# Moving transpose copies from VectorE to ScalarE in a stick-breaking attention, and its zero row to GpSimd

## The chip, the cores and the metric

The kernel is one program on one core of a Trainium2 chip. The metric is the time of one execution on the device, in microseconds (us), as the median over several runs. The engines are TensorE (PE; its weight loads are listed as PEld), VectorE (DVE), ScalarE (ACT), GpSimd (POOL) and SyncE (SP); transfers are issued by GpSimd and SyncE and carried by 16 DMA engines.

## The reference

Two transformer blocks with different mixers run one after the other over 1024 tokens of width 1024, in 32-bit floats. What matters here is one half of the second block's mixer:

```python
def stick_breaking_attention(q, k, v):
    ...
    def block(args):
        qb, blk = args
        z = jnp.einsum('bhqd,bhkd->bhqk', qb, kh).astype(jnp.float32) * (dh ** -0.5)
        q_pos = blk * QUERY_BLOCK + jnp.arange(QUERY_BLOCK)
        causal = key_pos[None, :] < q_pos[:, None]
        log_keep = jnp.where(causal, -jax.nn.softplus(z), 0.0)
        log_after = lax.cumsum(log_keep, axis=3, reverse=True) - log_keep
        w = jnp.where(causal, jnp.exp(jax.nn.log_sigmoid(z) + log_after), 0.0)
        return jnp.einsum('bhqk,bhkd->bhqd', w.astype(vh.dtype), vh)
```

There are 8 heads of 64 columns and query blocks of 128 rows. Beside it, `chunked_attention` (8 other heads, a softmax in a band of 9 chunks of 64) is the other half of the same mixer.

## The kernel before

The program is a sequence of stages; each engine has a function of its own for each stage, and runs its list in the order in which it is written. Semaphores (`mark`, `at`, `wait_ge`) tie the engines together. The stage of the change is `att2`, the second block's attention.

**Units.** `UNITS` lists 64 units (br, p, t): a pair of heads p and a block t of 128 queries. Units 0 to 31 (br 0) are the chunked attention, t from 0 to 7. Units 32 to 63 (br 1) are stick-breaking; within a pair t goes 6, 7, 4, 5, 2, 3, 0, 1. A unit of br 1 has (t + 1) blocks of 128 keys and two heads (hh 0 and 1).

**A unit of br 1, in words.** TensorE computes the scores of both heads and adds the mask by a matmul (`scores`, L3459 and L3468). ScalarE turns them into sigmoid(-z), the share of the stick that each key leaves (`exponents`, L3544). VectorE runs a product scan over them from the last key to the first (`left`, L3647): what is left of the stick. TensorE transposes that into PSUM banks 4 and 5 in turn, up to four blocks of 128 at a time (`turn`, L3480), and each such bank is copied to SBUF in the tile WT2. `turns_att2` says which engine copies: the entry's fifth field, "act" for ScalarE (L3555) or "dve" for VectorE (L3656). A unit with 1 or 2 blocks has one copy for both heads; with 3 or 4 blocks one for each head; with 5 or 6 blocks one more for both heads; with 7 or 8 two for each head. Then TensorE sums over values (`values_of`, L3500), once per two units. A weight is what is left before a key minus what is left after it; instead of subtracting in the weights, the kernel sums what is left against differences of neighbouring value rows.

**The difference work.** `steps(p)` on VectorE makes these differences once per pair of heads: `load_steps` (GpSimd, L3712) has loaded the values shifted by one row into `v_steps`, a slot of Sc2; its very first row must be zero (memset, L3632); then d = d - v (L3634) and v = v + s * d, s a column of 0 or 1 (L3636), both 1024 columns wide. `steps` is called for pair p in the step of the last but one unit of the pair before it.

**The order of the work.** In step u TensorE does the scores of unit u + 2, the transposes of turn entries 0 and 1 of unit u, half of the value sums of the group before, and the transposes of entries 2 and 3. ScalarE does, in this order: in even steps the high part of a finished output (`high`, L3571), the sigmoid of head 0 of unit u + 2, its copies among entries 0 and 1 of unit u, the sigmoid of head 1 of unit u + 2, its copies among entries 2 and 3. VectorE does: `steps` where it is due, in even steps the low part of a finished output (`low`, L3667, which frees the bank of the value sums in br 1), the scan of head 0 of unit u + 1, its copies among entries 0 and 1, the scan of head 1 of unit u + 1, its copies among entries 2 and 3. The scores of two units share a pair of banks per head: a unit of more than 512 keys uses both banks.

**GpSimd's queue in this stage** (`pool_att2`): the queries of a group of two units two groups ahead (L3704), and once per pair the keys (L3251), the values (L3252) and, from pair 4 of the eight on, the shifted values (L3712).

Of the kernel before, what the change touches and what calls it, by code (L numbers as in the profile page):

```python
# [9 lines left out]
ALU = mybir.AluOpType  # L10
# [449 lines left out]
def blk(i, n=128):  # L460
    return slice(i * n, (i + 1) * n)
# [2896 lines left out]
NU = len(UNITS)  # L3358
# [3 lines left out]
def span(br, t):  # L3362
    lo = max(0, t - 4) if br == 0 else 0
    return lo, (t + 1 - lo) * 128


def slot(u, hh):

    return (2 * u + hh) % NS


def score_at(u):

    return 512 * (u % 2) if span(UNITS[u][0], UNITS[u][2])[1] <= 512 else 0
# [7 lines left out]
def turns_att2():  # L3382

    out, n = [], 0
    for br, p, t in UNITS:
        m, unit = span(br, t)[1] // 128, []
        for c in range(0, m, 4):
            w = min(4, m - c)
            for heads in (((0, 1),) if w <= 2 else ((0,), (1,))):
                unit.append((heads, c, w, 4 + n % 2, "dve" if len(unit) % 2 else "act"))  # L3390
                n += 1
        out.append(unit)
    return out
# [11 lines left out]
def turned(k, u, x):  # L3405
    return (k.att2.dve if k.turns_att2[u][x][4] == "dve" else k.att2.act).at("turn", u, x)
# [9 lines left out]
def values_bank(g):  # L3416

    return 6 + g % 2 if g < NG // 2 else 6


def value_sums(g):

    br, p, t = UNITS[2 * g]
    if br:
        left, right = slice(0, 128), slice(128, 256)
        if t == 0:
            return [(0, left, True, True, True), (0, right, False, True, False), (1, right, True, False, True)]
        return ([(kb, slice(0, 256), False, kb == 0, False) for kb in range(t)]
                + [(t, left, True, False, True), (t, right, False, False, False), (t + 1, right, True, False, True)])
    kbs = range(max(0, t - 4), t + 2)  # L3430
    cols = {kb: slice(128 if kb > t else 0, 128 if kb == t - 4 else 256) for kb in kbs}
    order = [t] + [kb for kb in kbs if kb != t]
    return [(kb, cols[kb], True, kb == t, kb == order[-1]) for kb in order]


def v_steps(k, p):

    return k.Sc[:, 5 * (1 - p % 2), :].rearrange("p (t n) -> p t n", t=8)


def pe_att2(k, e, free):
    s, PS = k.att2, k.PS

    def claim(b):
        for x in free[b]:
            e.wait_ge(*x)

    def scores(u):
        br, p, t = UNITS[u]
        lo, n = span(br, t)  # L3450
        pn, g, at = 4 * br + p, u // 2, score_at(u)
        e.wait_ge(*k.in_pair[pn % 2].at(pn, 1))
        e.wait_ge(*k.in_q[g % 2].at(g))
        for a in range(0, n, 512):
            w = min(512, n - a)
            for hh in range(2):
                b, r = 2 * hh + (at + a) // 512, slice(64 * hh, 64 * hh + 64)
                claim(b)
                x = e.matmul(PS[:, b, 0:w], k.q2[r, g % 2, blk(t % 2)], k.k2[r, pn % 2, lo * 128 + a:lo * 128 + a + w],  # L3459
                             start=True, stop=br == 0 or a + w < n)  # L3460
                free[b] = [s.dve.at("max", u, hh) if br == 0 else s.act.at("keep", u, hh)]
                if br == 0 and a + w == n:
                    x.then_inc(*s.pe.mark("s", u, hh))
        if br:
            e.wait_ge(*k.proj2.act.at("mask"))
            c = at + n - 128
            for hh in range(2):
                e.matmul(PS[:, 2 * hh + c // 512, c % 512:c % 512 + 128], k.identr[:, :], k.maskr[:, :], start=False, stop=True).then_inc(*s.pe.mark("s", u, hh))  # L3468

    def turn(u, xs):  # L3470
        br, p, t = UNITS[u]
        for x in xs:
            if x >= len(k.turns_att2[u]):
                continue
            heads, c, w, b, eng = k.turns_att2[u][x]
            claim(b)
            for i, hh in enumerate(heads):
                e.wait_ge(*(s.act.at("exp", u, hh) if br == 0 else s.dve.at("left", u, hh)))
                for q in range(w):
                    y = e.transpose(PS[:, b, blk(w * i + q)], k.E2[:, slot(u, hh), blk(c + q)], k.ident[:, :])  # L3480
            y.then_inc(*s.pe.mark("turn", u, x))
            free[b] = [turned(k, u, x)]

    def values_of(g, half):
        br, p, t = UNITS[2 * g]
        pn, b = 4 * br + p, values_bank(g)
        sums = value_sums(g)
        m = len(sums) // 2
        if half == 0:
            for u in (2 * g, 2 * g + 1):  # L3490
                for x in range(len(k.turns_att2[u])):
                    e.wait_ge(*turned(k, u, x))
            if br:
                e.wait_ge(*s.dve.at("steps", p, 2))
            claim(b)
        for kb, cols, whole, first, last in sums[m:] if half else sums[:m]:
            v = k.v2[:, pn % 2] if whole else v_steps(k, p)
            for hh in range(2):
                r = slice(64 * hh, 64 * hh + 64)
                x = e.matmul(PS[r, b, cols], v[:, kb, r], k.WT2[:, g % 2, hh, kb, cols], start=first, stop=last, skip_group_check=True)  # L3500
        if half == 0:
            return
        free[b] = [s.dve.at("o", g) if br == 0 else s.dve.at("o_lo", g)]
        if br == 0:
            e.wait_ge(*s.dve.at("inv", 2 * g + 1))
            for i in range(2):
                for hh in range(2):
                    c = 2 * hh + i
                    x = e.matmul(PS[64 * hh:64 * hh + 64, b, blk(2 + i)], k.rr[:, g % 2, c:c + 1].to_broadcast([128, 64]), k.ident[:, :],
                                 start=True, stop=True, skip_group_check=True)  # L3510
        x.then_inc(*s.pe.mark("pv", g))

    scores(0)
    scores(1)
    for u in range(NU + 2):
        if u + 2 < NU:
            scores(u + 2)
        if u < NU:
            turn(u, (0, 1))
        if u >= 2:  # L3520
            values_of((u - 2) // 2, u % 2)
        if u < NU:
            turn(u, (2, 3))
    return free
# [74 lines left out]
def dve_att2(k, e):  # L3599
    s, PS, H = k.att2, k.PS, k.H  # L3600
# [26 lines left out]
    def steps(p):  # L3627

        v, d = k.v2[:, p % 2], v_steps(k, p)
        e.wait_ge(*k.in_pair[p % 2].at(4 + p, 1))  # L3630
        e.wait_ge(*k.in_steps[p % 2].at(p))
        e.memset(d[0:1, 0, :], 0.0).then_inc(*s.dve.mark("steps", p, 0))  # L3632
        e.wait_ge(*s.dve.at("steps", p, 0))
        e.tensor_tensor(d, d, v, ALU.subtract).then_inc(*s.dve.mark("steps", p, 1))  # L3634
        e.wait_ge(*s.dve.at("steps", p, 1))
        e.scalar_tensor_tensor(v, v, k.ident[:, 127:128], d, ALU.mult, ALU.add).then_inc(*s.dve.mark("steps", p, 2))  # L3636

    def left(u, hh):
        n, sl = span(1, UNITS[u][2])[1], slot(u, hh)
# [66 lines left out]

def load_steps(k, e, p):

    rows = k.d_v2.rearrange("b t p n -> (b t p) n")[1023:2047, blk(p)]
    if p == 1:  # L3710
        e.wait_ge(*k.att2.dve.at("max", NU // 2 - 1, 1))
    e.dma_start(v_steps(k, p), rows.rearrange("(t p) n -> p t n", p=128)).then_inc(*k.in_steps[p % 2].mark(p))  # L3712


def pool_att2(k, e):
    for u in range(NU + 2):
        if u % 2 == 0 and u // 2 + 2 < NG:
            load_queries(k, e, u // 2 + 2)
        if u == 2:
            load_pair(k, e, 1)  # L3720
        if u in (2, 4, 6):
            load_bias(k, e, u // 2)
        if u >= 10 and u % 8 == 2 and u // 8 + 1 < 8:
            load_pair(k, e, u // 8 + 1)
            if u // 8 + 1 >= 4:
                load_steps(k, e, u // 8 - 3)
# [176 lines left out]
def build(nc, A, OUT):  # L3903
    with ExitStack() as ctx:
# [148 lines left out]
        k.unit_hyena, k.unit_proj2, k.unit_branch = names.index("dfwd"), names.index("proj2"), names.index("br")  # L4053
        k.pairs_start, k.pairs_qkv, k.slots_qkv = pairs_start(), pairs_qkv(), slots_qkv()
        k.slots_proj2, k.turns_att2 = slots_proj2(), turns_att2()

        def at_qkv(q, h):
# [186 lines left out]
```

## Time and profile before

| | |
|---|---|
| median of 3 runs | 3166.64 us (3162.82 to 3170.88) |
| the profiled execution | 3170.88 us, span 3169.0 us, mean granted TensorE clock 0.984 |
| PE busy | 3066.7 us (97%) |
| PEld busy | 2415.3 us (76%) |
| DVE busy | 2284.9 us (72%) |
| ACT busy | 1259.5 us (40%) |
| POOL busy | 736.0 us (23%) |
| chain that ended last, by engine | PE 83%, DVE 11%, ACT 2%, issue 2%, DMA 2% |

The span is the time between the first and the last record of the profiled execution; times inside it are counted from its start. Busy shares are averages over a dozen stages. The att2 stage lies between about 2080 and 2321 us; its second half (br 1) begins at about 2185 us. Matmuls are pipelined and their ends are modelled, so "PE busy" doesn't mean a TensorE at its peak; an idle time of PE or PEld ahead of an instruction, and what ended it, tells more.

### The profile page before, as it was taken

How to read it: one execution, taken by the hardware profiler on the slowest of the kernel's cores; microseconds unless marked ns; L12 is line 12 of the kernel's file. 1: busy time of each engine (PE TensorE's matmuls, PEld its weight loads, DVE VectorE, ACT ScalarE, POOL GpSimd, SP SyncE). 2: the span in 40 equal slices, each digit the busy share in tenths (PEclk: the TensorE clock that was granted, in tenths of full speed). 3: DMA queues.
4: the chain of work that ended last, by engine and by line, in shares of the span. 5: the costliest groups of instructions: out<-in, count | busy, mean ns of one | idle time of the engine just before them, and what ended most of it. 6: DMA issues, size and time to landing. Idle time of an engine off the chain costs nothing.

```text
span 3169.0 us, 37593 instructions
## 1 busy us (share of the span) xinstructions
PE 3066.7 (97%) x14610; PEld 2415.3 (76%) x14610; DVE 2284.9 (72%) x3120; ACT 1259.5 (40%) x2036; POOL 736.0 (23%) x771
## 2 busy tenths in 40 slices
PE   7999999999999899999999999999999989999999
PEld 3577876777877788888877888866577867888787
DVE  6655456985747977778888666567844699999886
ACT  5431114771133433334454333366522344444443
POOL 1211101312111343321001344321123123333101
PEclk9999999999999999999999999999999999999999
DMA  6433352207634222227343335442133422222823
GB/s 225 160 121 134 139 211 107 87 1 252 241 128 153 96 87 80 87 94 279 109 130 121 95 119 177 174 155 63 56 108 112 148 87 81 86 87 72 299 88 112
DMA packets 118874, 408.96 MB, mean 129 GB/s; under 512 B 13768, under 2 KB 16392, under 8 KB 114218
## 3 DMA queue, kind: packets, MB, share of 16 engines
q1 hardware_dynamic: 65626, 200.42, 19.5%
q0 software_dynamic: 53072, 206.14, 18.2%
q8 instruction: 117, 1.92, 0.2%
q14 instruction: 59, 0.48, 0.0%
HBM read 323.60 MB, written 82.90 MB: 128 GB/s over the span
## 4 chain that ended last, share of the span: by engine, by line
PE 83%; DVE 11%; ACT 2%; issue 2%; DMA 2%; SPq 0%; POOL 0%; DVEq 0%; ACTq 0%; POOLq 0%
PE PS L455 23%; PE PS L457 23%; PE PS L456 23%; PE PS L1255 2%; PE PS L1295 2%; PE PS L3500 2%; PE PS L3480 2%; PE PS L3459 2%; DVE HL L411 2%; PE PS L1285 1%; DMA RAW<-in_w_whyp 1%; ACT HL L393 1%; DVE Xp L1110 1%; DVE H L750 0%; PE PS L3103 0%
## 5 line engine op out<-in xcount | busy, mean ns | idle before, releaser
L455 PE MATMUL PS<-H,HL 128*128 128x512 f32 x1920 | 761.7, 397 | 14.0 <-DVE H L3778 7.0
L456 PE MATMUL PS<-H,HL 128*128 128x512 f32 x1920 | 752.4, 392 | 0.0
L457 PE MATMUL PS<-H,HL 128*128 128x512 f32 x1920 | 752.1, 392 | 0.0
L393 ACT ACTIVATE HL<-RAW 128x512 fp32r<-128x512 f32 (+1 forms) x429 | 312.0, 728 | 614.8 <-PE PS L457 561.6
L411 DVE TENSOR_TENSOR HL<-RAW,HL 128x512 fp32r<-128x512 f32 (+1 forms) x429 | 402.7, 939 | 139.5 <-ACT HL L393 129.9
L455 PEld LDWEIGHTS PS<-H,HL 128*128 128x128 f32 x1920 | 363.7, 189 | 103.7 <-issue 18.9
L456 PEld LDWEIGHTS PS<-H,HL 128*128 128x128 f32 x1920 | 363.8, 189 | 76.8 <-issue 2.6
L457 PEld LDWEIGHTS PS<-H,HL 128*128 128x128 f32 x1920 | 363.3, 189 | 76.7
L455 PE MATMUL PS<-HT,HL 128*128 128x512 f32 x720 | 282.6, 393 | 17.9 <-DVE rows L2410 15.8
L456 PE MATMUL PS<-HT,HL 128*128 128x512 f32 x720 | 281.7, 391 | 0.0
L457 PE MATMUL PS<-HT,HL 128*128 128x512 f32 x720 | 281.5, 391 | 0.0
L393 ACT ACTIVATE HL<-SX 128x512 fp32r<-128x512 f32 x180 | 112.9, 629 | 248.0 <-PE PS L457 237.3
L455 PE MATMUL PS<-hsr,HL 128*128 128x512 f32 x464 | 182.1, 392 | 5.9 <-DVE hsr L2524 5.9
L457 PE MATMUL PS<-hsr,HL 128*128 128x512 f32 x464 | 181.5, 391 | 0.0
L456 PE MATMUL PS<-hsr,HL 128*128 128x512 f32 x464 | 181.4, 391 | 0.0
L455 PEld LDWEIGHTS PS<-HT,HL 128*128 128x128 f32 x720 | 136.1, 189 | 49.5 <-DVE HL L411 17.2
L457 PEld LDWEIGHTS PS<-HT,HL 128*128 128x128 f32 x720 | 136.1, 189 | 28.4
L456 PEld LDWEIGHTS PS<-HT,HL 128*128 128x128 f32 x720 | 136.2, 189 | 28.1
L411 DVE TENSOR_TENSOR HL<-SX,HL 128x512 fp32r<-128x512 f32 x180 | 133.1, 742 | 5.2 <-ACT HL L393 2.2
L328 POOL TENSOR_TENSOR SX<-RAW 128x512 f32<-128x512 f32 x56 | 75.6, 1350 | 244.9 <-DVE HL L411 198.0
L335 POOL TENSOR_TENSOR SX<-RAW,SX 128x512 f32<-128x512 f32 x56 | 106.5, 1902 | 92.7 <-DVE HL L411 92.7
L455 PEld LDWEIGHTS PS<-hsr,HL 128*128 128x128 f32 x464 | 87.6, 189 | 25.3 <-issue 6.9
(467 smaller groups left out, 5478.1 us busy)
## 6 DMA issues: line engine op xcount, KB each, us to landing
RAW<-in_w_up SPq DMA_DIRECT2D x100, 512.0 KB, 3.6
RAW<-in_w_down SPq DMA_DIRECT2D x82, 512.0 KB, 3.9
RAW<-in_w_proj SPq DMA_DIRECT2D x48, 512.0 KB, 3.6
scr_hid<-hidr POOLq DMA_DIRECT2D x36, 512.0 KB, 2.9
RAW<-in_w_wmodr SPq DMA_DIRECT2D x32, 512.0 KB, 4.4
HL<-in_w_dfwd POOLq DMA_DIRECT2D x16, 1024.0 KB, 7.1
HL<-in_w_dinv POOLq DMA_DIRECT2D x16, 1024.0 KB, 5.5
RAW<-in_w_wout SPq DMA_DIRECT2D x26, 512.0 KB, 4.5
```

Source lines behind the costliest of these rows:

```text
L328: e.tensor_tensor(SX[:, 0, :], b[:, 0:512], b[:, 512:1024], ALU.add).then_inc(*signal.mark(j, "s1"))
L335: e.tensor_tensor(SX[:, 2, :], a[:, 512:1024], SX[:, 1, :], ALU.subtract).then_inc(*signal.mark(j, "s4"))
L393: e.activation(part_slot(k, p)[0], src, ACT.Copy).then_inc(*k.high.mark(j, x))
L411: e.tensor_tensor(lo, part_source(k, j, x)[0], hi.bitcast(F32), ALU.subtract).then_inc(*k.low.mark(j, x))
L455: e.matmul(out, lh, rh, start=first, stop=False, skip_group_check=goes_on)
L456: e.matmul(out, lh, rl, start=False, stop=False, skip_group_check=goes_on)
L457: return e.matmul(out, ll, rh, start=False, stop=last, skip_group_check=goes_on)
L1255: x = e.matmul(k.PS[:, 3 * m + c, 0:b - a], k.q1[r, h % 2, blk(t)], k.k1[r, h % 2, a:b], start=True, stop=True)
L1295: x = e.matmul(PS[:, 7, 0:128], k.WT1[:, j % 2, kb, :], k.v1[:, j // 8 % 2, kb, :], start=(kb == 0), stop=(kb == 9))
L3459: x = e.matmul(PS[:, b, 0:w], k.q2[r, g % 2, blk(t % 2)], k.k2[r, pn % 2, lo * 128 + a:lo * 128 + a + w], start=True, stop=br == 0 or a + ...
L3480: y = e.transpose(PS[:, b, blk(w * i + q)], k.E2[:, slot(u, hh), blk(c + q)], k.ident[:, :])
L3500: x = e.matmul(PS[r, b, cols], v[:, kb, r], k.WT2[:, g % 2, hh, kb, cols], start=first, stop=last, skip_group_check=True)
```

## The change

Three things. In br 1 every copy of transposed blocks goes to ScalarE (br 0 keeps its split). The memset of the zero row moves from VectorE to GpSimd and ahead of the load, and the load is cut so that it doesn't write that row: 127 partitions (rows shifted within a block of 128), and one partition with 7 rows (the rows that cross from one block to the next). VectorE's `steps` waits for both loads and for GpSimd's memset, and has one instruction and one wait on itself less.

```diff
-                unit.append((heads, c, w, 4 + n % 2, "dve" if len(unit) % 2 else "act"))
+                unit.append((heads, c, w, 4 + n % 2, "dve" if br == 0 and len(unit) % 2 else "act"))
...
-                e.wait_ge(*s.dve.at("steps", p, 2))
+                e.wait_ge(*s.dve.at("steps", p, 1))
...
-        e.wait_ge(*k.in_steps[p % 2].at(p))
-        e.memset(d[0:1, 0, :], 0.0).then_inc(*s.dve.mark("steps", p, 0))
+        e.wait_ge(*k.in_steps[p % 2].at(p, 1))
+        e.wait_ge(*s.pool.at("first", p))
+        e.tensor_tensor(d, d, v, ALU.subtract).then_inc(*s.dve.mark("steps", p, 0))
         e.wait_ge(*s.dve.at("steps", p, 0))
-        e.tensor_tensor(d, d, v, ALU.subtract).then_inc(*s.dve.mark("steps", p, 1))
-        e.wait_ge(*s.dve.at("steps", p, 1))
-        e.scalar_tensor_tensor(v, v, k.ident[:, 127:128], d, ALU.mult, ALU.add).then_inc(*s.dve.mark("steps", p, 2))
+        e.scalar_tensor_tensor(v, v, k.ident[:, 127:128], d, ALU.mult, ALU.add).then_inc(*s.dve.mark("steps", p, 1))
...
-    rows = k.d_v2.rearrange("b t p n -> (b t p) n")[1023:2047, blk(p)]
+    s, d, src = k.att2, v_steps(k, p), k.d_v2[1][:, :, blk(p)].rearrange("t p n -> p t n")
     if p == 1:
-        e.wait_ge(*k.att2.dve.at("max", NU // 2 - 1, 1))
-    e.dma_start(v_steps(k, p), rows.rearrange("(t p) n -> p t n", p=128)).then_inc(*k.in_steps[p % 2].mark(p))
+        e.wait_ge(*s.dve.at("max", NU // 2 - 1, 1))
+    at = k.in_steps[p % 2]
+    e.memset(d[0:1, 0, :], 0.0).then_inc(*s.pool.mark("first", p))
+    e.dma_start(d[1:128], src[0:127]).then_inc(*at.mark(p, 0))
+    e.dma_start(d[0:1, 1:8], src[127:128, 0:7]).then_inc(*at.mark(p, 1))
```

## Rows read from the trace of the kernel before

**Rows 1.** Windows: one pair's stretch; window, its length, busy us per engine, clock, DMA.

```profile
2249.70:2282.40 32.70, 31.83 (x236) 19.89 (x234) 28.93 (x32) 16.79 (x33) 4.50 (x7) 1.00 0.21 66
```

**Rows 2.** The chain of waits in order of time: start, us, what.

```profile
2217.91 1.24 DVE Sc L3634
...
2250.53 1.24 DVE Sc L3634
...
2283.14 1.24 DVE Sc L3634
```

**Rows 3.** Who waited for whom, PEld over three pairs: us in total, times, longest.

```profile
PEld PS L3500 <- DVE H L3667: 3.1, 6, 0.8
...
PEld PS L3480 <- DVE WT L3656: 1.8, 6, 0.4
```

**Rows 4.** Groups by form, one pair: shapes xcount, busy us, mean ns, idle before.

```profile
L3555 ACT ACTIVATE WT<-PS 128x512 f32<-128x512 f32 x8 | 4.8, 595 | 1.8 <-PE PS L3480 1.6
L3656 DVE COPY WT<-PS 128x512 f32<-128x512 f32 x7 | 4.7, 676 | 1.4 <-PE PS L3480 1.4
...
L3544 ACT ACTIVATE E<-PS 128x640 f32<-128x640 f32 x2 | 1.4, 709 | 1.4 <-PE PS L3468 1.4
...
L3656 DVE COPY WT<-PS 128x384 f32<-128x384 f32 x2 | 1.1, 532 | 0.0
L3555 ACT ACTIVATE WT<-PS 128x384 f32<-128x384 f32 x2 | 1.0, 490 | 0.2
...
L3632 DVE MEMSET Sc<- 1x128 f32 x1 | 0.2, 165 | 0.0
```

**Rows 5.** Timeline of the same pair: start, us, engine, line, instruction [idle before].

```profile
2249.35 0.69 DVE L3656 COPY WT<-PS 128x512 f32<-128x512 f32 x1 [0.50 <-PE PS L3480]
...
2249.95 0.41 DVE L3647 TENSOR_TENSOR_SCAN E<-E,PS 128x128 f32<-128x128 f32 x1
...
2250.59 0.38 ACT L3571 ACTIVATE H<-PS 128x256 fp32r<-128x256 f32 x1 [0.82 <-PE PS L3500]
...
2252.99 0.42 DVE L3667 TENSOR_TENSOR H<-PS,H 128x256 fp32r<-128x256 f32 x1
...
2253.46 1.08 PE L3500 MATMUL PS<-WT,Sc 128*64 128x256 f32 x8 [0.60 <-DVE H L3667]
...
2261.59 0.59 ACT L3555 ACTIVATE WT<-PS 128x512 f32<-128x512 f32 x1
...
2262.07 0.71 ACT L3544 ACTIVATE E<-PS 128x640 f32<-128x640 f32 x1
...
2263.34 1.56 PE L3459 MATMUL PS<-k,q 64*128 64x512 f32 x8
...
2266.72 0.82 ACT L3544 ACTIVATE E<-PS 128x768 f32<-128x768 f32 x1
...
2267.48 0.42 PEld L3480 LDWEIGHTS PS<-ident,E 128*128 128x128 f32 x4 [0.18 <-DVE WT L3656]
...
2268.07 0.92 PE L3459 MATMUL PS<-k,q 64*128 64x384 f32 x4
```

**Rows 6.** DMA issues by line: count, KB each, median us from issue to landing.

```profile
Sc<-scr_v POOLq DMA_DIRECT2D x4, 512.0 KB, 6.5
...
scr_rq<-rq POOLq DMA_DIRECT2D x4, 16.0 KB, 1.7
```

**Rows 7.** Timeline of GpSimd's queue around one load of shifted values.

```profile
2268.52 0.89 POOL L3712 DMA_DIRECT2D Sc<-scr_v  x1
2274.24 0.56 POOL L3704 DMA_DIRECT2D q<-scr_qk  x1 [4.83 <-PE PS L3468]
```

**Rows 8.** Windows: 2 us while these loads run; the last two are DMA share, GB/s.

```profile
2270.00:2272.00 2.00, 2.00 (x19) 1.07 (x17) 2.00 (x3) 0.83 (x2) 0.00 (x0) 1.00 0.88 254
```

**Rows 9.** Groups of GpSimd by form: its memset in the whole span.

```profile
L1521 POOL MEMSET power<- 128x2 f32 x1 | 0.1, 119 | 0.0
```

## The prediction

> **What bounds the kernel now.** I read the page first: TensorE is busy 97% of the span and carries 83% of the chain that ended last, so this kernel is paid for in tensor time, and an edit to another engine is worth only the stretches in which the tensor engine waits for that engine. The edit sits in the second attention, in its second half (stick-breaking, units 32 to 63), four head pairs of eight units. Then I read the busy time of one pair's stretch [rows 1]: TensorE 31.8 of 32.7 us at full granted clock (2.4 GHz), VectorE 28.9, ScalarE 16.8, GpSimd 4.5. The chain of waits [rows 2] shows the difference work for the block differences (L3634) on the chain three times, at 2217.91, 2250.53 and 2283.14; the pairs repeat each other 32.6 us apart, so one pair read closely stands for all. Third, who TensorE's weight loads waited for over these three pairs [rows 3]: 3.1 us for VectorE's L3667, 1.8 us for VectorE's copies L3656. The reader should see how small that is: 4.9 us of waits that VectorE ends, although VectorE is 88% busy.
>
> **The copies that move.** Of each pair's turn copies, VectorE has the odd ones. Counted from the table: units of 3 and of 4 to 6 blocks have one, units of 7 and 8 have two; that is 6 of 512 columns and 2 of 384 per pair, 32 in all. On VectorE they are 6 x 0.676 + 2 x 0.532 = 5.1 us a pair; on ScalarE the same forms take 6 x 0.595 + 2 x 0.490 = 4.6 us [rows 4]. So VectorE goes to about 23.6 us of 32.7 and ScalarE to about 21.4: neither is full. What counts is where in the order the copies come.
>
> *Ahead of the difference work.* In unit t=3 VectorE waits 0.50 us for the transposes of its copy, copies (2249.35), and only then does the last scan of 128 columns (2249.95), the memset, and the two 1024-column operations; L3667 starts at 2252.99 and TensorE's sums, which need its bank, wait 0.60 us for it until 2253.46 [rows 5]. Without the copy VectorE is ahead by 0.50 + 0.60 = 1.10 us (the scan's input is older). Without the memset it gains 0.165 us of work [rows 4], 0.2 us with the gap behind it. Together 1.3 us, more than the 0.60 us that TensorE waits. What is late next? L3667 also needs ScalarE's L3571, which starts at 2250.59, 2.4 us before it; it is not late even if ScalarE's extra copy pushes it by 0.5. So TensorE gets the whole 0.60 us here.
>
> *In the large units.* ScalarE does, per unit: sigmoid of head 0 of the unit two ahead, first copy, sigmoid of head 1, third copy. The second copy now stands between the first copy and the second sigmoid, and queued behind it are that sigmoid and, behind this, TensorE's scores of the next unit when both need the same banks. ScalarE's pitch for a copy is 2262.07 - 2261.59 = 0.48 us. The sigmoid of 640 columns begins at 2262.07 and takes 0.709 [rows 4], done at 2262.78; the scores that need its bank begin at 2263.34: 0.56 us of cover against 0.48. One unit later the sigmoid at 2266.72 takes 0.82, done 2267.54, against scores at 2268.07: 0.53 of cover [rows 5]. So the moved copies are hidden by a hair, while the release of the banks that TensorE turns into (0.18 us of wait at 2267.48) comes from ScalarE at about the same moment as from VectorE now. I charge 0.15 us over these two places, the hand-over to TensorE that the bare durations leave out, and so carry 0.45 of the 0.60 us through. If that cover were gone, each copy would cost its 0.48. In the small units TensorE waits neither for VectorE's copies nor for the sigmoids, so I take zero there.
>
> *How often.* The difference work of pair 0 falls into the change-over from the first half, where other waits rule, and the last pair has none behind it. Three passages: 3 x 0.45 = 1.35 us. Bounds: the gain can't exceed what VectorE makes TensorE wait, 4.9 us [rows 3]. The loss from the order on ScalarE can't exceed all 32 copies laid on the path, 24 x 0.595 + 8 x 0.490 = 18.2 us. I choose near the gain's end since the rows show cover for each copy that has something behind it.
>
> **The load that is split.** Removed: one transfer of 128 partitions x 8 rows of 512 bytes per pair. Added, on GpSimd: a memset of 1 x 128, a transfer of 127 partitions x 8 rows, one of 1 partition x 7 rows. The nearest memset on GpSimd, 128 x 2, took 0.119 us [rows 9]; VectorE's of this very row takes 0.165 [rows 4]. Issuing costs 0.89 us now [rows 7]; the second transfer adds at least the 0.55 of a short issue and at most another 0.89. GpSimd has nothing else to do until the query load of 2274.24, for which it waits 4.83 us [rows 7], so under 2 us more costs nothing. What else is queued there (the query loads and the next pair's keys) waits for TensorE, not for the queue. Landing now takes 6.5 us [rows 6] and the difference work begins 14.6 us after the issue in the copy at 2268.52 (to 2283.14 [rows 2]), 13.3 us once VectorE is 1.3 us ahead. Cover: 6.8 us. The extra wait of VectorE on GpSimd's memset ends 13 us before it is asked for. Price zero, as long as 127 partitions travel as 128 do.
>
> **The sum.** Profiled span 3169.0 and execution 3170.9 (1.9 us lie around the span); minus 1.35 gives 3169.5. The median of the three runs is 4.2 us below that execution, 3166.6, so the forecast for the median is 3165.2.
>
> **Rivals.** First, *the 127-partition load goes to one DMA engine*, which ends on the other side. While the present loads of 512-byte rows run, the 16 engines move 254 GB/s at a busy share of 0.88 [rows 8]: 18 GB/s an engine. 520 KB on one engine would take 29 us, plus the 1.7 us that a 16 KB transfer needs at all [rows 6]: 31 us for what now takes 6.5. VectorE would stand at the difference work for 31 - 13.3 = 18 us, and the query load issued behind it would partly sit on the same engine; the scans and then TensorE stop. Four pairs: about +71 us, 3237 (2.2% slower). It decides from a landing of 13.3 us; above about 16 us per load, the loss leaves the measurement's noise. For it: 127 is prime, so it can't be dealt evenly; no transfer of GpSimd in this trace has such a shape. Against: nothing in the rows says that the partitions have to be dealt evenly; at eight or fewer per engine it is the same work as now. The Trainium skill, "DMA: Bandwidth & Descriptors", section "Why a DMA increments its semaphore by 16 and not by 1", has both: the number of engines is the largest up to 16 that divides the slowest dimension, which makes 127 partitions one engine; and an exception seen on trn2, by which some direct copies issued by GpSimd take all 16 with the partitions rounded up per engine, 127 among its examples. By the rule this rival comes, by the exception the forecast stands. No row here shows either. I give the rival 0.17.
>
> Second, *ScalarE's order becomes the bound*: the copy in front of the second sigmoid is not covered, and TensorE's scores wait for it. Against it is 0.5 us of cover at both places, for it that the cover is only just enough. Price 0.48 to 0.6 a copy; 20 of the 32 copies would have to hit for 9.5 us, and all give +18, 3185. If only the copies in front of the second sigmoid of the four large units hit, 4 x 4 x 0.5 = 8 us minus 1.35: 3173, still no change. Beyond 0.3%: 0.02.
>
> Third, *VectorE's relief is worth all its waits*: minus 4.9, 3161.7; still within noise. That anything beats 0.3% for the better would need 9.5 us where 4.9 are there: 0.03, mostly for the measurement.
>
> **How the numbers follow.** About 0.3% (9.5 us) is what a measurement of this kernel can tell from no change. Forecast and its neighbours inside that: 0.78. One-engine load 0.17, ScalarE beyond noise 0.02: slower 0.19. Faster 0.03. The range runs from the gain's bound with the lowest run's distance taken off (3166.6 - 4.9 - 3.8 = 3158) to ScalarE's bound (3166.6 + 18.2 = 3185, of which I take 3182, as the last copies of a pair have nothing behind them); the one-engine case stays outside, with 0.17.
>
> **What the changed profile would show.** Right: no copy L3656 on VectorE after the first half, 32 more on ScalarE; difference work 32.2 us apart instead of 32.6; VectorE's busy time near 23.6 per pair; the 0.60 us wait of the sums for L3667 gone; landing of the first part of the load near 6.5 us. Wrong: a landing above 13 us, VectorE idle ahead of the difference work with a DMA as releaser, the pairs 50 us apart; or TensorE's score loads waiting for ScalarE's sigmoid in every large unit, and the pairs above 33 us apart.

## The result and the profile after

The kernel after takes 3283.03 us (3279.61 to 3284.72, 4 runs) against 3166.93 before (4 runs beside it): ratio 1.0366, 95% interval 1.0348 to 1.0383. It is 116 us slower. The forecast was no change; the case that came true is the first rival, the load of 127 partitions that isn't dealt over the DMA engines, which had been given 0.17 and a price of 71 us.

Where the time is shows in one pair. The timeline of the kernel after around the load of pair 1 (L3712 is now GpSimd's memset, L3713 the 127-partition load, L3714 the one of one partition, L3633 the difference work):

```profile
2232.09 0.19 POOL L3712 MEMSET Sc<- 1x128 f32 x1
...
2236.95 6.71 POOL L3713 DMA_DIRECT2D Sc<-scr_v  x1 [4.67 <-issue]
...
2243.66 0.53 POOL L3714 DMA_DIRECT2D Sc<-scr_v  x1
...
2269.73 1.22 DVE L3633 TENSOR_TENSOR Sc<-Sc,v 128x1024 f32<-128x1024 f32 x1 [24.80 <-issue]
2269.99 1.14 POOL L3703 DMA_DIRECT2D q<-scr_qk  x2 [25.81 <-issue]
...
2272.73 3.18 PE L3459 MATMUL PS<-k,q 64*128 64x512 f32 x8 [25.95 <-DMA q<-scr_qk]
```

GpSimd turns to the load at 2232.28, stands 4.7 us, and issues for 6.7 us where the whole load of before took 0.89 [rows 7]. Everything has landed at 2269.7: 37.4 us after GpSimd turned to it, where before it was 6.5 after the issue [rows 6]. VectorE stands 24.8 us ahead of the difference work. GpSimd doesn't issue the next query loads before that moment either, after standing 25.8 us, and TensorE's scores get their queries 2.7 us later still. So two things come late together, and TensorE stands 26 us. The difference works of the later pairs are 61.0 and 60.4 us apart (2269.73, 2330.70, 2391.06), where the kernel before has 32.6.

What the DMA engines did, after: windows of the same stretch (the last three columns are granted clock, DMA share, GB/s), and the counts of packets from 2237 to 2270.

```profile
2237.00:2243.60 6.60, 6.29 (x60) 4.46 (x59) 3.91 (x6) 4.42 (x11) 6.60 (x1) 1.00 0.01 2
...
2250.00:2254.00 4.00, 0.00 (x0) 0.00 (x0) 0.00 (x0) 0.00 (x0) 0.00 (x0) 0.71 0.19 26
2254.00:2258.00 4.00, 0.00 (x0) 0.00 (x0) 0.00 (x0) 0.00 (x0) 0.00 (x0) 0.50 0.19 26
...
2262.00:2266.00 4.00, 0.00 (x0) 0.00 (x0) 0.00 (x0) 0.00 (x0) 0.00 (x0) 0.50 0.06 22
2266.00:2270.00 4.00, 0.00 (x0) 0.00 (x0) 0.27 (x1) 0.00 (x0) 0.01 (x1) 0.50 0.05 15
```

```profile
DMA packets 2081, 0.60 MB, mean 18 GB/s; under 512 B 1946, under 2 KB 1953, under 8 KB 2080
```

Nothing moves while GpSimd issues; then 26 to 22 GB/s, a tenth of the 254 of before [rows 8], in some 1950 packets below 512 bytes. A share of 0.06 is one engine of 16; the 0.19 before it is three, at hardly more GB/s. The profile doesn't name the engines, so what it shows is a load on one to three of them, at a rate not far above the 18 that one engine was reckoned at. Before, the same kind of stretch (2266 to 2282, with keys, values, shifted values and queries, 1.84 MB) needed 529 packets in all:

```profile
DMA packets 529, 1.84 MB, mean 115 GB/s; under 512 B 80, under 2 KB 80, under 8 KB 528
```

Who waited for whom in the stage after, TensorE's longest: four times some 27 us. And the time from issue to landing of the two loads; both loads count on one semaphore, so the first figure can be met by counts of the second, and the end of both is the second issue plus its 26 us.

```profile
PE PS L3459 <- DMA q<-scr_qk: 79.6, 3, 27.2
PE PS L3459 <- issue: 29.6, 1, 29.6
```

```profile
Sc<-scr_v POOLq DMA_DIRECT2D x4, 508.0 KB, 21.7
...
Sc<-scr_v POOLq DMA_DIRECT2D x4, 3.5 KB, 26.4
```

That is 109.2 of the 114.4 us by which the span grew. A part of the rest is the clock: while TensorE stands, the granted clock falls to 0.50 (1.2 GHz) from 1.00 (2.4 GHz), and the first scores after the stop take 3.18 us against 1.77 before. At 1.4 us a pair, four pairs make 5.6 us, about the 5.2 that are left.

### The profile page after: what moved, and what is told of

Read it like the earlier page. It is cut to its first block, busy times and chain, and to the rows that moved or that the text cites. A ratio compares the mean times of both kernels' runs of the same rounds, so it can differ in the third digit from the quotient of the medians.

```text
span 3283.4 us, 37603 instructions
## 1 busy us (share of the span) xinstructions
PE 3072.4 (94%) x14610; PEld 2417.2 (74%) x14610; DVE 2268.7 (69%) x3084; ACT 1273.8 (39%) x2068; POOL 760.8 (23%) x779
## 4 chain that ended last, share of the span: by engine, by line
PE 81%; DVE 10%; issue 5%; ACT 2%; DMA 2%; SPq 0%; POOL 0%; DVEq 0%; ACTq 0%; POOLq 0%
PE PS L455 22%; PE PS L457 22%; PE PS L456 22%; PE PS L3459 2%; PE PS L1255 2%; PE PS L1295 2%; PE PS L3480 2%; PE PS L3500 2%; DVE HL L411 2%; PE PS L1285 1%; DMA RAW<-in_w_whyp 1%; ACT HL L393 1%; DVE Xp L1110 1%; DVE H L750 0%; PE PS L3103 0%
## 5 line engine op out<-in xcount | busy, mean ns | idle before, releaser
L3459 PE MATMUL PS<-k,q 64*128 64x128 f32 (+3 forms) x384 | 91.3, 538 | 114.0 <-DMA q<-scr_qk 79.6
L3459 PEld LDWEIGHTS PS<-k,q 64*128 64x128 f32 x384 | 39.6, 200 | 149.1 <-issue 137.0
```

## The experiments

All runs but three stand against the kernel before at 3168.4 us (21 runs beside each of two groups). Beside the other three (the load cut by rows, the keys cut, the copies divided anew) it ran once, 3163.39 us; its other runs lie between 3162.8 and 3172.5, so a single run can't tell a few microseconds, and single runs are read by stretches of the trace.

**Each half alone.**

```diff
-                unit.append((heads, c, w, 4 + n % 2, "dve" if len(unit) % 2 else "act"))
+                unit.append((heads, c, w, 4 + n % 2, "dve" if br == 0 and len(unit) % 2 else "act"))
```

> Only the copies go to ScalarE; the load of 128 partitions and VectorE's memset stay. Theory A (the split load costs everything, the copies are covered): 1 to 2 us below the kernel before, no change that can be measured; pairs 32.2 us apart instead of 32.6, TensorE's 0.60 us wait of the value sums for L3667 gone. Rival B (ScalarE's order is what costs): some of the 114 us of span appears here, at least 8 us, with TensorE's scores waiting for the sigmoid.

Measured: 3171.46 us, ratio 1.0006 (0.9997 to 1.0015, 11 runs): no change that can be measured. The trace resolves more. TensorE's timeline, copies alone, one pair:

```profile
2246.51 1.77 PE L3459 MATMUL PS<-k,q 64*128 64x512 f32 x8
...
2248.83 1.08 PE L3500 MATMUL PS<-WT,Sc 128*64 128x256 f32 x8
...
2250.64 0.36 PEld L3459 LDWEIGHTS PS<-k,q 64*128 64x128 f32 x4 [0.49 <-ACT E L3544]
...
2252.55 0.44 PE L3468 MATMUL PS<-maskr,identr 128*128 128x128 f32 x2
...
2259.24 1.67 PE L3459 MATMUL PS<-k,q 64*128 64x512 f32 x8
...
2262.70 1.09 PE L3480 MATMUL PS<-ident,E 128*128 128x128 f32 x8
2263.72 0.94 PE L3459 MATMUL PS<-k,q 64*128 64x384 f32 x4
...
2278.76 1.45 PE L3459 MATMUL PS<-k,q 64*128 64x512 f32 x6
```

And the same places before (with 2263.34 and 2268.07 of [rows 5]):

```profile
2250.48 1.77 PE L3459 MATMUL PS<-k,q 64*128 64x512 f32 x8
...
2256.51 0.44 PE L3468 MATMUL PS<-maskr,identr 128*128 128x128 f32 x2
...
2266.89 1.25 PE L3480 MATMUL PS<-ident,E 128*128 128x128 f32 x8
...
2283.09 1.77 PE L3459 MATMUL PS<-k,q 64*128 64x512 f32 x8
```

The pairs are 2278.76 - 2246.51 = 32.25 us apart against 32.61: 0.36 a pair, where 0.45 had been forecast. But the gain doesn't come from where the forecast put it. The value sums do start 0.66 us sooner after the scores (2.32 instead of 2.98); yet from these scores to the mask of the next large unit it is 6.04 us against 6.03. The time reappears as a wait for ScalarE's sigmoid, which must free the banks of the next scores (0.49 us, at 2250.64) and itself waits for an earlier mask. The gain comes later: mask to scores 6.69 against 6.83, on to the transposes of the second large unit 3.46 against 3.55, and on to the next scores 1.02 against 1.18, 0.39 in all; those are the places where TensorE waited for a bank to be copied empty. The window of this pair has VectorE at 24.75 and ScalarE at 20.51 us (the prediction had about 23.6, with the memset gone too, and 21.4):

```profile
2246.00:2278.70 32.70, 32.62 (x244) 20.58 (x240) 24.75 (x25) 20.51 (x42) 4.50 (x7) 1.00 0.22 68
```

The other half, with the copies divided as before:

```diff
-                unit.append((heads, c, w, 4 + n % 2, "dve" if br == 0 and len(unit) % 2 else "act"))
+                unit.append((heads, c, w, 4 + n % 2, "dve" if len(unit) % 2 else "act"))
```

> Only the load and the memset are changed as in the kernel after; the copies stay shared between VectorE and ScalarE. Theory A: the whole loss, 112 to 118 us over the kernel before (ratio 1.035 to 1.038). Rival B: less than 105 us. VectorE should stand some 25 us ahead of each of the four difference works.

Measured: 3284.36 us, ratio 1.0365 (1.0351 to 1.0380), 116 us over the kernel before. The load is the whole loss; ScalarE's order is cleared.

**Is it the 127 partitions, or the small row beside them?**

```diff
-    e.dma_start(d[1:128], src[0:127]).then_inc(*at.mark(p, 0))
+    e.dma_start(d[1:113], src[0:112]).then_inc(*at.mark(p, 0))
+    e.dma_start(d[113:128], src[112:127]).then_inc(*at.mark(p, 1))
```

> The kernel after, but the load of 127 partitions is cut into one of 112 and one of 15; the single-partition load of 7 rows stays. Theory A (127 is what the spreading over the engines fails on): issues of about 0.9 us each, all landed 6 to 9 us after the issue, the difference work never waits, the time is that of the copies alone (about 3165). Rival C (the single-partition load of 7 rows is what comes late, it landed 26 us after its issue): the time stays at about 3283. Rival D (any count that is not a multiple of 16 goes to one engine): the 15 partitions alone take about 22 x 15 / 127 = 3 us, hidden too, so this run can't tell D from A.

Measured: 3167.16 us, ratio 0.9995 (0.9986 to 1.0003, 11 runs). With the row load still there (landed in 6.0 us), the loss is gone. The second issue of this kernel, 15 partitions (its loads share a semaphore too; VectorE has no wait here that a load ends):

```profile
Sc<-scr_v POOLq DMA_DIRECT2D x4, 60.0 KB, 6.0
```

```diff
-    e.memset(d[0:1, 0, :], 0.0).then_inc(*s.pool.mark("first", p))
+    e.memset(d[0:1, :, :], 0.0).then_inc(*s.pool.mark("first", p))
...
-    e.dma_start(d[0:1, 1:8], src[127:128, 0:7]).then_inc(*at.mark(p, 1))
```

> The kernel after without the load of one partition x 7 rows; its partition is set to zero over all 8 rows by GpSimd instead, so the differences of 7 rows are left out of the computation. Theory A: almost all of the loss stays, since the 127-partition load alone holds GpSimd's queue: 3265 to 3283, VectorE standing 20 us or more ahead of the difference work. Rival C: back to about 3165.

This kernel leaves out the differences of 7 rows, so only its time counts. Measured: 3279.32 us in one run; without the row load the 127-partition load lands 32.8 us after its issue begins, which is where both end in the kernel after (6.7 + 26.4 = 33.1). The row load costs nothing of its own, and the few busy engines are those of the 127-partition load. Windows of this kernel:

```profile
2245.00:2250.00 5.00, 0.00 (x0) 0.00 (x0) 0.00 (x0) 0.00 (x0) 0.00 (x0) 0.58 0.19 26
...
2255.00:2260.00 5.00, 0.00 (x0) 0.00 (x0) 0.00 (x0) 0.00 (x0) 0.00 (x0) 0.50 0.07 22
```

**Which counts of partitions?**

```diff
-    e.dma_start(d[1:128], src[0:127]).then_inc(*at.mark(p, 0))
+    for i, (x, y) in enumerate({0: [(1, 127), (127, 128)], 1: [(1, 121), (121, 128)], 2: [(1, 65), (65, 128)], 3: [(1, 114), (114, 128)]}[p]):
+        e.dma_start(d[x:y], src[x - 1:y - 1]).then_inc(*at.mark(p, i))
```

> The kernel after, with the load of 127 partitions cut otherwise for each pair: pair 0 126 + 1, pair 1 120 + 7, pair 2 64 + 63, pair 3 113 + 14. If the number of engines is the largest number up to 16 that divides the partitions (rule R): 126 on 14 engines, 120 on 15, 64 on 16, 63 on 9, 14 on 14, all hidden behind the 12.6 us of cover; 113 is prime and goes to one engine: VectorE stands about 20 us ahead of the last difference work only, the span is 25 to 29 us above the kernel before. Rival D (every count that is no multiple of 16 goes to one engine): pairs 0, 1, 2 and 3 all stand, pair 2 for a shorter time, 80 us or more in all. Rival E (only more than 120 or so partitions below 128 fail): pair 0 stands too.

Measured: 3184.30 us in one run, span 3182.4. The DMA issues (126, 120, 113, 63 partitions by their KB), and VectorE's wait ahead of the difference work, which occurs once, in pair 3:

```profile
Sc<-scr_v POOLq DMA_DIRECT2D x1, 504.0 KB, 6.1
Sc<-scr_v POOLq DMA_DIRECT2D x1, 480.0 KB, 6.0
Sc<-scr_v POOLq DMA_DIRECT2D x1, 452.0 KB, 19.6
...
Sc<-scr_v POOLq DMA_DIRECT2D x1, 252.0 KB, 6.1
```

```profile
DVE Sc L3633 <- issue: 18.8, 1, 18.8
```

126, 120 and 63 are no multiples of 16, and none of them makes VectorE wait; 113, a prime, does, and its difference work starts 30.1 us after that issue. (Loads that share a semaphore can show too short a landing, as the 19.6 does; the wait is what counts.) The loss, 16 us in this run, is less than the 25 to 29 expected: the load is a ninth smaller, and GpSimd stood only 0.67 us ahead of it, not 4.7. Nor did GpSimd stop behind it. It issued the next query loads at 2272.26 and 2276.47, while the 113 partitions were still on their way, yet they landed only with them:

```profile
q<-scr_qk POOLq DMA_DIRECT2D x2, 128.0 KB, 21.0
```

```profile
PE PS L3459 <- DMA q<-scr_qk: 17.1, 1, 17.1
```

So a query load behind the slow one is late even where GpSimd doesn't hold it back. Why GpSimd stands ahead of and behind the 127 partitions and hardly at the 113 stays open.

**Is it the number of partitions alone, or with several rows in each?**

```diff
-    e.dma_start(d[1:128], src[0:127]).then_inc(*at.mark(p, 0))
-    e.dma_start(d[0:1, 1:8], src[127:128, 0:7]).then_inc(*at.mark(p, 1))
+    rows = k.d_v2[1].rearrange("t p n -> (t p) n")[127:1023, blk(p)]
+    e.dma_start(d[:, 1:8], rows.rearrange("(t p) n -> p t n", p=128)).then_inc(*at.mark(p, 0))
+    e.dma_start(d[1:128, 0], src[0:127, 0]).then_inc(*at.mark(p, 1))
```

> The kernel after, with the shifted rows loaded as 128 partitions x 7 rows and 127 partitions x 1 row; nothing writes the zero row. Theory A with the loss in proportion to what one engine must carry: an eighth of it, issue 6.7 / 8 = 0.8 us, transfer 22 / 8 = 3 us, landed some 9 us after GpSimd turned to it, within 12.6 us of cover: no wait, about 3165. Rival F (a fixed stop of GpSimd's queue for such a shape, whatever its size): a loss of 10 us or more.

Measured: 3169.81 us, ratio 1.0003 (0.9994 to 1.0012). No loss; but the load of 127 x 1 was issued in 0.562 us, as fast as one of 112 x 1 (0.561 in the next kernel), not in the 0.8 of an eighth. Nor is there a rest on one engine. By an estimate, 63.5 KB at the 22 GB/s of the windows above would keep one engine busy 3 us longer than the others; here most engines are busy until about 2240.5, and nothing moves after 2241.5:

```profile
2239.50:2240.50 1.00, 1.00 (x8) 0.51 (x5) 1.00 (x3) 0.14 (x1) 0.00 (x0) 1.00 0.98 279
2240.50:2241.00 0.50, 0.50 (x7) 0.50 (x6) 0.50 (x1) 0.50 (x2) 0.25 (x1) 1.00 0.53 155
2241.00:2241.50 0.50, 0.50 (x6) 0.29 (x5) 0.24 (x1) 0.50 (x2) 0.33 (x1) 1.00 0.07 16
```

That raised the question of the shape.

```diff
+    e.dma_start(d[1:113, 0], src[0:112, 0]).then_inc(*at.mark(p, 1))
+    e.dma_start(d[113:128, 0], src[112:127, 0]).then_inc(*at.mark(p, 2))
```

> As 128 partitions x 7 rows, 112 x 1 and 15 x 1: every part can be dealt to 15 or 16 engines. All three edits of the change are kept, the zero row is GpSimd's. Expected 1 to 2 us below the kernel before; against the copies alone it should differ by less than 1 us, since the memset is 0.165 us on VectorE where VectorE has slack. Rival: the three issues on GpSimd (2.5 us) delay the query load: a loss of a few us.

Measured (these two in place of the 127 x 1): 3168.07 us, ratio 0.9996 (0.9987 to 1.0005). The whole change with a load that can be dealt out costs and gains nothing that can be measured.

```diff
-    e.dma_start(d[1:128], src[0:127]).then_inc(*at.mark(p, 0))
+    n = (1, 2, 4, 8)[p]
+    for i in range(8 // n):
+        e.dma_start(d[1:128, n * i:n * i + n], src[0:127, n * i:n * i + n]).then_inc(*at.mark(p, i))
```

> The kernel after, with the load of 127 partitions x 8 rows cut by rows, otherwise for each pair: pair 0 eight loads of 127 x 1, pair 1 four of 127 x 2, pair 2 two of 127 x 4, pair 3 one of 127 x 8. The bytes of a pair are the same everywhere. Theory S (a transfer that has one run per partition is dealt over all engines even with 127 partitions, one with several runs per partition isn't): pair 0 issues in 0.56 us each and never waits; pairs 1, 2 and 3 issue in about 6.7 us together and wait some 25 us each, about +85 us in all. Rival P (the 127 x 1 load was carried by one engine too and was only small): pair 0 waits as the others do, about +110 us.

Measured: 3224.52 us in one run, 61 over the single run of the kernel before. VectorE's difference work of pairs 0 to 3, from its timeline, and the issues by size:

```profile
2171.87 1.21 DVE L3633 TENSOR_TENSOR Sc<-Sc,v 128x1024 f32<-128x1024 f32 x1
2222.95 1.23 DVE L3633 TENSOR_TENSOR Sc<-Sc,v 128x1024 f32<-128x1024 f32 x1 [11.49 <-issue]
2271.98 1.23 DVE L3633 TENSOR_TENSOR Sc<-Sc,v 128x1024 f32<-128x1024 f32 x1 [13.51 <-issue]
2332.63 1.23 DVE L3633 TENSOR_TENSOR Sc<-Sc,v 128x1024 f32<-128x1024 f32 x1 [25.43 <-issue]
```

```profile
Sc<-scr_v POOLq DMA_DIRECT2D x8, 63.5 KB, 3.5
Sc<-scr_v POOLq DMA_DIRECT2D x4, 127.0 KB, 11.6
Sc<-scr_v POOLq DMA_DIRECT2D x2, 254.0 KB, 17.5
Sc<-scr_v POOLq DMA_DIRECT2D x1, 508.0 KB, 21.7
```

The same bytes in eight loads of 127 x 1 never make VectorE wait: taken with the single load of 127 x 1 above, 127 partitions with one row each are dealt out. With two rows or more in a load VectorE waits. My figure of 25 us for each of these pairs was too high (61 us in all, not 85): four loads cost 11.5 us and two 13.5. The issue times were off the other way: four loads of 127 x 2 keep GpSimd for 14.5 us and two of 127 x 4 for 9.2, not 6.7 together. Cut into parts, the first part moves while GpSimd issues the next (35 to 39 GB/s from 2205 to 2213, during the issues of pair 1), whereas the whole load moves nothing before its 6.7 us of issue are over.

```diff
-    e.dma_start(k.k2[:, s, :], k.d_qk2[8 * br + 4 + p]).then_inc(*at.mark(n, 0))
+    if n >= 4:
+        e.dma_start(k.k2[0:127, s, :], k.d_qk2[8 * br + 4 + p][0:127]).then_inc(*at.mark(n, 0))
+        e.dma_start(k.k2[127:128, s, :], k.d_qk2[8 * br + 4 + p][127:128]).then_inc(*at.mark(n, "last"))
```

> The kernel before, with the load of the keys of the stick-breaking pairs (128 partitions x 4 KB, one run per partition) cut into 127 + 1 partitions. Theory S: issued in about 0.55 us and landed after 4 us as before, no loss. Rival Q (127 partitions always go to one engine): 508 KB at 23 GB/s is 22 us, the keys are wanted about 16 us after their issue and the query load stands behind them: each of three or four pairs loses 6 us or more, 20 us in all.

Measured: 3168.60 us in one run, beside one of 3163.39 for the kernel before: not 20 us more, and within the spread of the kernel before; 508 KB in 127 partitions with one run of 4 KB each:

```profile
k<-scr_qk POOLq DMA_DIRECT2D x4, 508.0 KB, 4.1
```

This figure too is read off a shared semaphore, but two things agree. While only the keys of a pair can move (the load of the values is still being issued), the engines are all busy, at nine times the rate of the slow load:

```profile
2233.60:2234.00 0.40, 0.40 (x4) 0.05 (x2) 0.40 (x1) 0.00 (x0) 0.40 (x1) 1.00 1.01 205
```

And the stage is no longer: from the third query load ahead of the split keys to the first matmul of the next stage it is 161.5 us (2157.46 to 2318.93) against 161.4 before (2159.62 to 2321.03).

**What is late, and what stands behind it.** Both loads from SyncE's queue, the memset stays on GpSimd:

```diff
+    e.dma_start(d[1:128], src[0:127]).then_inc(*at.mark(p, 0))
+    e.dma_start(d[0:1, 1:8], src[127:128, 0:7]).then_inc(*at.mark(p, 1))
```

> The kernel after, with both loads of the shifted rows issued from SyncE's queue; GpSimd keeps the memset. Theory A in two parts, what the load is late and what it holds up behind it: if one engine carries it here too (23 GB/s, 22 us), the difference work still waits, about 22 + 2 - 12.6 = 11 us a pair, but the query loads pass on GpSimd's queue: 35 to 60 us over the kernel before. Rival G (the whole loss was GpSimd's issuing, not the one engine): about 3165.

Measured: 3229.57 us in one run, 61 over the kernel before. SyncE's timeline and VectorE's waits:

```profile
2162.46 26.27 SPq L3725 DMA_DIRECT2D Sc<-scr_v  x1
```

```profile
DVE Sc L3635 <- issue: 64.5, 4, 16.8
```

The load is late here too, 16.1 us a pair instead of 25, though expected at 11 (and 35 to 60 us in all), and SyncE can't finish its next issue for 26 us; but GpSimd's query loads pass. For most of the transfer this is one engine of 16:

```profile
2232.00:2236.00 4.00, 0.00 (x0) 0.00 (x0) 0.00 (x0) 0.00 (x0) 0.00 (x0) 0.50 0.07 22
```

So with the slow transfer moved off GpSimd's queue about half of the loss is left. The other half went with GpSimd's standing, its long issue and the late query loads together; the runs don't part these three.

**Is the copy ahead of the second sigmoid what takes back part of the gain?**

```diff
-                unit.append((heads, c, w, 4 + n % 2, "dve" if len(unit) % 2 else "act"))
+                unit.append((heads, c, w, 4 + n % 2, "dve" if len(unit) == 1 and (br == 0 or m > 4) or br == 0 and len(unit) % 2 else "act"))
```

> The kernel before, with the copies of the stick-breaking units divided otherwise: VectorE keeps the second copy of units of 5 to 8 blocks (the one that would stand ahead of ScalarE's second sigmoid), ScalarE takes the fourth copy and the second copy of the units of 3 and 4 blocks. If the relief of VectorE ahead of the difference work is what gives 0.36 us a pair and the copy ahead of the sigmoid takes some of the 0.60 back, the pairs are 32.0 to 32.1 us apart; if VectorE's scans are what binds after the difference work, 32.4 or more. In time no more than 2 us, not to be seen without many runs.

Measured: 3166.29 us in one run. By the query loads of its trace (2228.85, 2261.41, 2293.65) the pairs are 32.56 and 32.24 us apart. The expected 32.0 to 32.1 is in neither, so the copy ahead of the sigmoid isn't what took the time back; the sigmoid itself is, as the copies-alone trace shows. The 0.3 us between the two pairs lie in one stretch, 8.63 us from 2252.78 to 2261.41 against 8.32 in the pairs beside it; why stays open.

## Why the prediction was wrong, step by step

*The split load at a price of zero* is the step that failed: "Price zero, as long as 127 partitions travel as 128 do." They don't, if a partition has several rows: all had landed 37.4 us after GpSimd turned to the load, not 6.5 after its issue, and this alone made the kernel 116 us slower. The condition was named, the rival behind it described, and then weighed at 0.17 without a row for either side. "What else is queued there ... waits for TensorE, not for the queue" failed with it: GpSimd held the query loads back for 25.8 us. That the forecast and its range stayed at no change was a choice about a shape that the trace didn't contain.

*The rival's price*, 71 us, was too low by 45. Its 31 us of landing became 37.4: the transfer itself took 26 us where 29 had been reckoned, but the 6.7 us of issue ahead of any movement and the 4.7 us of standing ahead of that were not in the sum. VectorE's wait is therefore 24.8 instead of 18. The query load was to "partly sit on the same engine", at no price of its own; in fact GpSimd issues it only when all has landed, and TensorE starts 2.7 us after that, at a lowered clock.

The Trainium skill, "DMA: Bandwidth & Descriptors", section "Why a DMA increments its semaphore by 16 and not by 1", says that the number of engines is the largest one up to 16 that divides the slowest dimension, and that on trn2 some direct copies issued by GpSimd take all 16 instead. The traces agree with both: 126, 120 and 63 partitions without a wait beside 113 with one of 18.8 us, and from SyncE a DMA share of 0.07 for 127, agree with the rule; 127 x 1 row and 127 x 4 KB without a wait agree with the exception. In these runs what divides the two, for loads of GpSimd, is whether a partition has one run or several. The share of 0.19, three engines, early in the slow load of GpSimd is not the one engine that the rule gives for 127; it is unexplained.

*The copies.* That they are covered on ScalarE was right: 1.0006. The size came near, 0.36 for 0.45 us a pair, but partly by luck, since the path was wrong: "TensorE gets the whole 0.60 us here" failed. I had checked L3571 as what is late next, and not the sigmoid of the unit just scored, which frees the banks for the scores that follow. The gain came from the banks emptied sooner, which I had called about equal.

*ScalarE's order as the bound* fell: no measurable loss with all 32 copies moved. *All of VectorE's waits regained* fell too: 0.36 a pair, not 4.9 in all. *The memset* on GpSimd took 0.19 us and changed nothing that can be measured: with it there (and the load in three dealt parts) and with it on VectorE the ratios are 0.9996 and 1.0006, their intervals overlapping.

No version here beats the kernel before by more than its measurement is uncertain; the two with a dealt-out load have 0.9995 (0.9986 to 1.0003) and 0.9996 (0.9987 to 1.0005).

## What to carry to other kernels

When an edit changes the shape of a transfer and the trace has no transfer of that shape, its price is not that of the old one: take the two ends (dealt over all engines, or carried by one) and let both into the range. Cutting one partition off a tile of 128 to spare a 0.17 us memset cost 29 us a pair; 112 + 15 of the same rows cost nothing. And when a wait is removed, follow every resource of the next instruction, its banks too, before the saved time is booked.

## What the runs showed of the hardware

- A load issued by GpSimd of 127 partitions x 8 rows of 512 bytes moves at 15 to 27 GB/s in some 1950 packets below 512 bytes, and takes 6.7 us to issue; 128 x 8 takes 0.89 and lands in 6.5. The same 127 partitions with one row a load issue in 0.53 to 0.56 us each, and eight such loads come in time.
- After such a load GpSimd issued no further load until all had landed: 25.8 us. Behind 113 x 8 it went on issuing, and the next two query loads landed 19 to 23 us after their issue, with the slow load. Ahead of the load it stood 4.7 us with 127 partitions and 0.67 with 113; why wasn't tried.
- From SyncE's queue the same shape moves at 22 GB/s with a DMA share of 0.07, one engine of 16, and holds up the next issue for 26 us.
- With TensorE standing, the granted clock was 0.71 and then 0.50 in the windows shown, and the first scores after it took 3.18 us for 1.77.
